# The Hyena filter network's activations with row tiles innermost

## The chip, the cores and the metric

The kernel runs on all 8 cores of one Trainium2 chip, as one program that each core runs on its own data. Each core has TensorE (PE) for matrix products, VectorE (DVE), ScalarE (ACT), GpSimd (POOL) and SyncE (SP), which issues most of the transfers. The metric is the device time of the slowest core, in microseconds (us).

## The reference

The reference is two layers' worth of work of a diffusion backbone on 2,048 latent and 128 context tokens of width 1,024. The change touches one part of it, the Hyena group's long convolutions, whose filters are themselves made by a small network:

```python
def hyena_filter_fft(L, w1, b1, w2, b2, w3, freq):
    ...
    feats = jnp.concatenate([t[:, None], jnp.cos(ang), jnp.sin(ang)], axis=-1)
    h = jnp.sin(fr[0] * (feats @ w1.astype(f32) + b1.astype(f32)))
    h = jnp.sin(fr[1] * (h @ w2.astype(f32) + b2.astype(f32)))
    h = (h @ w3.astype(f32)).reshape(L, HY_ORDER, 2, D_HY)
    ...
    h = h * jnp.exp(-t[:, None] * deltas[None, :])[:, None, None, :]
    h_fwd = h[:, :, 0]
    h_bwd = h[:, :, 1]
    circ = jnp.concatenate([h_fwd, jnp.zeros((1, HY_ORDER, D_HY), f32), h_bwd[:0:-1]], axis=0)
    return jnp.fft.rfft(circ, axis=0)

def fft_long_conv(u, k_f, bias):
    ...
    U = jnp.fft.rfft(u, n=2 * L, axis=1)
    y = jnp.fft.irfft(U * k_f[None], n=2 * L, axis=1)[:, :L]
    return y + u * bias.astype(jnp.float32)
```

The 64 values a position that stand ahead of `w3` are called the hidden activations below. Before and after this lie the shared input projection, an RG-LRU group with gates and scans, the output projection and a gated feed-forward part.

## The kernel before

The program has three stages, each a block of instructions for every engine: `in_proj` (modulation, normalization, the input projection and the RG-LRU group), `hyena` (the long convolutions) and `tail` (output projection and feed-forward part). At the end of a stage all engines meet at a barrier, which shows as a branch that waits. Order inside a stage is the order of the code on each engine, with semaphores between engines; in `hyena` it is written out by hand, in the strings START, FIRST, BOTH and LAST, which name batches: t (taps), g (f_first, the filter's first transform), h (f_second, its second one), r, f, s, b, p, k (the convolution's steps), C (context).

The filter network itself (`mlp`) runs early in `in_proj`. Positions are counted in 34 row tiles of 128: 32 for the latent filter's 4,096 taps, 2 for the context filter's 256. The network works on two halves of 2,176 positions at once, one half on partitions 0 to 63 and one on 64 to 127, so its output stands half by half; SP stores it to the scratch tensor `hidden` in HBM, 64 x 4,352 words, in two transfers (L446).

At the end of `in_proj`, SP loads what the filter needs (`load_filter_inputs`): decay, w3, the first transform's table, and `hidden` back into SBUF. There it is laid out for the taps' product: the hidden activations are the stationary operand, 128 positions at a time, on 64 partitions for the forward taps and on the other 64 for the backward taps; w3 is the moving operand and has both directions' weights on its 128 partitions. Each column of the stationary operand so has 64 live words and 64 zeros. Which half is live depends on the place in the tile: the first 64 columns of a latent tile are forward taps, the last 64 backward taps, and of the two context tiles one is all forward and one all backward. GpSimd fills the zeros with four memsets. SP loads for each direction one transfer with the latent tiles (L407: 64 partitions x 32 tiles x 64 words, so runs of 256 bytes) and one with its context tile (L408: 64 x 128 words). SP then loads the first channel tile's v and several tables (`load_first_turn`), and stores the last results.

In `hyena`, TensorE's first batches are the taps (L1445), four products a batch, each followed by VectorE's product with the decay (L1666) and TensorE's first transform (L1449). ScalarE evicts it into `hy_sent` (L1544), SP sends the eight pieces to HBM (f_first_send, L1348) and fetches them in another order (f_first_fetch, L1339) for the second transform (L1457), which needs all eight. The first fetch also waits for all stores of the stage before. The send of piece j stands ahead of the fetch of piece j - 2 in SP's order.

Of the kernel before, what the change touches and what calls it, by code (L numbers as in the profile page):

```python
# [13 lines left out]
P = 128  # L14
# [12 lines left out]
HY_FH = 64  # L27
# [33 lines left out]
SHIFT1, SCALE1, GATE1, SHIFT2, SCALE2, GATE2 = (KM * j for j in range(N_MOD))  # L61
LAT, CTX = 0, 1

FILLED = {"mlp": 3, "act_c": 5, "hyena": 9}

ADA_EARLY = 2 * D_MODEL
LATE_TILES = N_MOD * KM - ADA_EARLY // P
# [134 lines left out]
def in_proj(nc, sem, d, keep):  # L202


    with ExitStack() as ctx:
# [154 lines left out]
        with nc.Block() as block:  # L360
            @block.sync
            def _(sp):
# [34 lines left out]
                def load_filter_inputs():  # L397

                    loaded = early_loaded["filter"]
                    sp.dma_start(early["decay"], d["decay"][0]).then_inc(loaded, 16)  # L400
                    sp.dma_start(early["w3"], d["mlp_w3"][0].rearrange("p o n -> p (o n)")).then_inc(loaded, 16)
                    sp.dma_start(early["filter_first_table"], d["filter_first_table"]).then_inc(loaded, 16)
                    sp.wait_ge(filled, FILLED["hyena"])
                    for way in range(2):
                        half = slice(way * HY_FH, way * HY_FH + HY_FH)
                        to, of = by_position(early["hidden"][half]), by_position(d["hidden"])
                        sp.dma_start(to[:, 0:32, half], of[:, 0:32, half]).then_inc(loaded, 16)  # L407
                        sp.dma_start(to[:, 32 + way], of[:, 32 + way]).then_inc(loaded, 16)  # L408

                def load_first_turn(names):  # L410

# [524 lines left out]
            def _(pool):  # L936
# [40 lines left out]
                pool.wait_ge(hidden_stored, 32)  # L977

                pool.wait_ge(x_gated, NB * CT)
                upper, lower = by_position(early["hidden"][HY_FH:]), by_position(early["hidden"][:HY_FH])  # L980
                for n, part in enumerate((upper[:, :33, :HY_FH], upper[:, 32, HY_FH:], lower[:, :32, HY_FH:], lower[:, 33])):
                    nc.gpsimd.memset(part, 0.0).then_inc(filled, 1)
                    pool.wait_ge(filled, FILLED["act_c"] + n + 1)
                pool.wait_ge(scanned, 12 * CT)
# [210 lines left out]
def hyena(nc, sem, d, keep, finished):  # L1195


    with ExitStack() as ctx:
# [67 lines left out]
        with nc.Block() as block:  # L1266
# [91 lines left out]
            def _(pe):  # L1358
                def batch(stage, j, ct, order, turn, f_turn):
# [77 lines left out]
                    elif stage == "taps":  # L1437

                        if turn is None and j == 0:
                            pe.wait_ge(filter_loaded, 16 * 7)  # L1440
                        if j == 0 and f_ct(order, turn, ct):
                            pe.wait_ge(w3_loaded, f_ct(order, turn, ct) * 16)
                        for q in range(4):
                            rt = 4 * j + q
                            last = pe.matmul(four(bank)[:, q], hidden[:, rt * P:rt * P + P],  # L1445
                                             w3[:, f_order(order, turn)], start=True, stop=True)
                    elif stage == "f_first":
                        pe.wait_ge(out["taps"], f_turn * 8 + j + 1)
# [25 lines left out]
                    elif stage == "ctx_back":  # L1474
                        pe.wait_ge(out["ctx_forward"], turn + 1)
                        pe.wait_ge(out["ctx_taps"], turn + 1)
                        if turn == 0:
                            pe.wait_ge(ctx_inv_loaded, 16)
                        pe.wait_ge(out["ada_turn"], turn * LATE_PER_TURN + LATE_PER_TURN)
                        for part in range(2):  # L1480
                            last = pe.matmul(ctx_bank[:, 1, :P], ctx_y[:, part], ctx_inv[:, part],
                                             start=(part == 0), stop=(part == 1))
                    elif stage == "ctx_taps":
                        if turn is not None:
                            pe.wait_ge(out["ctx_turn"], turn + 1)
                        for half in range(2):
                            last = pe.matmul(ctx_bank[:, 1, P * half:P * half + P],
                                             hidden[:, POS_LAT + half * P:POS_LAT + half * P + P],
                                             w3[:, f_order(order, turn)], start=True, stop=True)
                    elif stage == "ctx_filter":  # L1490
                        pe.wait_ge(out["ctx_taps"], f_turn + 1)
                        if turn is not None:
                            pe.wait_ge(ctx_biased, turn + 1)
                        else:
                            pe.wait_ge(ctx_fwd_loaded, 16)
                        for part in range(2):
                            for half in range(2):
                                last = pe.matmul(ctx_bank[:, 0, P * part:P * part + P], ctx_fwd[:, half, part],
                                                 ctx_taps[:, half], start=(half == 0), stop=(half == 1))
                    elif stage == "ada":  # L1500
                        pe.wait_ge(ada_loaded[j % 2], turn * 32 + (j // 2 * 16 + 16))
                        if j == 0:
                            pe.wait_ge(out["ctx_forward"], turn + 1)
                        else:
                            pe.wait_ge(out["ada_turn"], turn * LATE_PER_TURN + j)
                        for k in range(KM):
                            group = k % 4
                            q = slice(COND_COLS * group, COND_COLS * group + COND_COLS)
                            last = pe.matmul(ada_sums[q], keep["act_c"][:, k], wada[j % 2][:, k],
                                             start=(k < 4), stop=(k >= 4))  # L1510
                    elif stage == "ada_turn":
                        pe.wait_ge(out["ada"], turn * LATE_PER_TURN + j + 1)
                        last = pe.matmul(ada_turned, ada_rows[:], keep["pick"][:], start=True, stop=True)
                    else:
                        return
# [112 lines left out]
            def _(dve):  # L1628
                def batch(stage, j, ct, order, turn, f_turn):
# [27 lines left out]
                        last.then_inc(biased, 1)  # L1657
                    elif stage == "taps":
                        if turn is None and j == 0:
                            dve.wait_ge(filter_loaded, 16 * 7)  # L1660
                        if j == 0 and f_ct(order, turn, ct):
                            dve.wait_ge(decay_loaded, f_ct(order, turn, ct) * 16)
                        dve.wait_ge(mm[stage], f_turn * 8 + j + 1)
# [636 lines left out]
    return forward.transpose(1, 0, 2, 3), np.stack([back_re, back_im], 1)  # L2300


def filter_tables():

    f32 = np.float32
# [4 lines left out]
    for rt in range(ROW_TILES):  # L2310
        if rt < 32:
            length, n = SEQ_LAT, 64 * (m // 2) + slot_b(rt // 4, m % 2, rt % 4)
        else:
            length, n = SEQ_CTX, 128 * (rt - 32) + m
        pos = np.where(n < length, n, 2 * length - n).astype(f32)
        t = pos / f32(length - 1)
        omega = f32(2.0 * math.pi) * pos / f32(length)
        angle = omega[:, None] * bands[None, :]
        feats[:, rt * P:rt * P + P] = np.concatenate([t[:, None], np.cos(angle), np.sin(angle)], 1).T
        row = np.exp(-t[:, None] * deltas[None, :])  # L2320
        row[n == length] = 0.0
        decay[:, :, rt, :] = row.reshape(P, CT, P).transpose(1, 0, 2)
# [102 lines left out]
def layout(x_prompt, x_sample, state_rglru, c, c_ctx, w_ada, b_ada, g_norm1, g_norm2, w_in, rg_conv_w, rg_conv_b,  # L2425
# [31 lines left out]
        "w_down": units(w_down[0]).reshape(KM, P, 2, HALF_KF, P).transpose(0, 2, 1, 3, 4),  # L2457
        "ident": np.eye(P, dtype=f32), "feats": feats, "decay": decay,
        "filter_first_table": filter_first.astype(f32), "second_table": second.astype(f32), "back1_table": back1.astype(f32),
        "ctx_forward_table": ctx_forward.astype(f32),  # L2460
    }
    params, tail_params = (np.concatenate([parts[name] for name in names if name in parts], 1)
                           for names in (PARAMS, TAIL_PARAMS))
# [29 lines left out]
```

## Time and profile before

| what | value |
|---|---|
| median of the runs | 1400.72 us (3 runs, 1386.09 to 1404.84) |
| the profiled execution | 1403.6 us |
| its span, first to last instruction of the slowest core (core 6) | 1401.8 us |
| spans of the other cores | 1374.9 to 1394.8 us |
| TensorE busy | 1256.7 us, 90% of the span |
| TensorE weight loads busy | 1066.8 us, 76% |
| VectorE, ScalarE, GpSimd busy | 64%, 51%, 29% |

Times in the profile are those of the profiled execution, counted from its first instruction, on core 6. Weight loads (PEld) run beside the products, so the two shares don't add up. A product in 32-bit floats passes twice, so one matmul of the code is two weight loads and two products in the rows.

### The profile page before, as it was taken

To read this page: it belongs to the slowest core of one execution; us is meant where nothing else is said; L and a number is where in the kernel's file an instruction comes from. 1 tells how busy PE (TensorE), PEld (TensorE's weight loads), DVE (VectorE), ACT (ScalarE), POOL (GpSimd) and SP (SyncE) were. 2 spreads that over 40 slices of the span, in tenths; PEclk is the share of its full clock that TensorE was granted. 3 is DMA by queue.
4 is the path that set the end of the run, shared out by engine and by line. 5 is a ranking of instruction groups with operands and counts; after the bars stand their busy time and mean duration, and the time that the engine had idled before them with its cause. 6 is when DMAs were issued, how large, how long until landed. Compare 5 with 4: busy or idle time off the path is not lost. (4 is left out here: it accounts for less than half of the span.)

```text
span 1401.8 us, 21063 instructions; the slowest of 8 cores (1374.9 to 1401.8 us)
## 1 busy us (share of the span) xinstructions
PE 1256.7 (90%) x7984; PEld 1066.8 (76%) x7984; DVE 898.9 (64%) x1460; ACT 712.2 (51%) x1272; POOL 405.9 (29%) x343
## 2 busy tenths in 40 slices
PE   5588999999999986599999998999878989999997
PEld 2376777777777674487869786878768879999996
DVE  5678469469469492445546644565443798999853
ACT  4563551542542742356757674666555445554541
POOL 4354323322332340031313212220214354232211
PEclk9689999999999997799999999999998899999999
DMA  8640021012011059865676857685743332444460
GB/s 262 182 155 31 16 72 69 15 61 73 22 57 63 21 128 266 251 205 182 197 220 194 227 170 222 185 238 152 231 135 98 144 105 88 142 147 151 155 206 33
DMA packets 125460, 195.17 MB, mean 139 GB/s; under 512 B 16622, under 2 KB 87662, under 8 KB 121710
## 3 DMA queue, kind: packets, MB, share of 16 engines
q1 hardware_dynamic: 116720, 158.63, 37.6%
q10 hardware_dynamic: 8640, 35.20, 8.0%
q8 instruction: 64, 1.05, 0.3%
q14 instruction: 36, 0.29, 0.1%
HBM read 146.63 MB, written 46.96 MB: 138 GB/s over the span
## 5 line engine op out<-in xcount | busy, mean ns | idle before, releaser
L1606 POOL TENSOR_TENSOR early<-early,home 128x512 f32<-128x512 f32 x64 | 85.3, 1337 | 312.6 <-ACT early L1554 312.4
L1875 PE MATMUL tail_banks<-tail_in_hi,tail_w_split 128*128 128x272 f32 (+1 forms) x656 | 148.8, 317 | 0.9 <-POOL tail_w_split L2055 0.9
L1055 PE MATMUL in_banks<-xh_rest,in_w_hi 128*128 128x512 f32 (+2 forms) x384 | 138.2, 360 | 0.0
L1055 PE MATMUL in_banks<-xl_rest,in_w_hi 128*128 128x512 f32 (+2 forms) x384 | 135.2, 352 | 0.0
L1055 PE MATMUL in_banks<-xh_rest,in_w_lo 128*128 128x512 f32 (+2 forms) x384 | 135.2, 352 | 0.0
L481 ACT ACTIVATE padded<-in_banks 128x384 f32<-128x384 f32 (+1 forms) x78 | 33.1, 468 | 164.0 <-PE in_banks L1055 74.4
L1875 PEld LDWEIGHTS tail_banks<-tail_in_hi,tail_w_split 128*128 128x128 f32 x656 | 112.6, 189 | 1.1 <-issue 1.0
L1875 PE MATMUL tail_banks<-tail_in_lo,tail_w_split 128*128 128x272 f32 (+1 forms) x328 | 103.9, 317 | 0.0
L1411 PE MATMUL conv_bank<-hy_spectrum,early 128*128 128x128 f32 x512 | 73.5, 296 | 23.1 <-DMA hy_spectrum<-swap_first_dram 21.2
L2146 DVE SCALAR_TENSOR_TENSOR ffn_hidden<-grid,tail_early,ffn_hidden 128x256 f32<-128x256 f32 x176 | 87.3, 496 | 10.5 <-ACT grid L2016 5.0
L1445 PEld LDWEIGHTS filter_bank<-early 128*128 128x128 f32 x512 | 64.8, 197 | 34.0 <-issue 26.8
L1673 DVE COPY home<-filter_bank 64x512 f32<-64x512 f32 x64 | 44.5, 695 | 66.9 <-ACT home L1566 41.2
L1411 PEld LDWEIGHTS conv_bank<-hy_spectrum,early 128*128 128x128 f32 x512 | 66.9, 207 | 26.6 <-issue 23.7
L1666 DVE TENSOR_TENSOR hy_by_channel<-filter_bank,early 128x512 f32<-128x512 f32 x64 | 44.0, 690 | 67.0 <-PE filter_bank L1445 62.0
L1457 PE MATMUL filter_bank<-f_spectrum,early 128*128 128x128 f32 x512 | 66.0, 279 | 20.9 <-issue 19.2
L1457 PEld LDWEIGHTS filter_bank<-f_spectrum,early 128*128 128x128 f32 x512 | 61.4, 194 | 26.0 <-issue 24.3
L1055 PE MATMUL in_banks<-xh_first,in_w_hi 128*128 128x512 f32 x160 | 71.2, 445 | 10.1 <-ACT y_own L489 5.5
L1445 PE MATMUL filter_bank<-early 128*128 128x128 f32 x512 | 69.1, 283 | 12.1 <-PEq L360 11.1
L1055 PEld LDWEIGHTS in_banks<-xl_rest,in_w_hi 128*128 128x128 f32 x384 | 72.3, 188 | 8.7
L1055 PEld LDWEIGHTS in_banks<-xh_rest,in_w_lo 128*128 128x128 f32 x384 | 72.2, 188 | 8.7
L1055 PEld LDWEIGHTS in_banks<-xh_rest,in_w_hi 128*128 128x128 f32 x384 | 72.2, 188 | 8.7
L140 POOL TENSOR_TENSOR in_w_hi<-in_w_whole,zero 128x1024 fp32r<-128x1024 f32 x20 | 46.3, 2316 | 110.4 <-PE in_banks L1055 83.1
(270 smaller groups left out, 3256.1 us busy)
## 6 DMA issues: line engine op xcount, KB each, us to landing
swap_f_first_dram<-hy_sent SPq DMA_DIRECT2D x64, 256.0 KB, 5.5
f_spectrum<-swap_f_first_dram SPq DMA_DIRECT2D x64, 256.0 KB, 4.8
swap_first_dram<-hy_sent SPq DMA_DIRECT2D x64, 256.0 KB, 3.8
hy_spectrum<-swap_first_dram SPq DMA_DIRECT2D x64, 256.0 KB, 4.9
tail_early<-w_up_in SPq DMA_DIRECT2D x29, 512.0 KB, 3.9
in_w_whole<-w_in_in SPq DMA_DIRECT2D x20, 512.0 KB, 3.6
home<-x_rows_in SPq DMA_DIRECT2D x17, 512.0 KB, 7.9
pre_dram<-in_result SPq DMA_DIRECT2D x8, 1088.0 KB, 5.4
```

What stands on the lines that cost most here:

```text
L140: nc.gpsimd.tensor_tensor(wb["hi"][:, u], wb["whole"][:], wb["zero"], ALU.add).then_inc(wb["hi_ready"], 1)
L481: last = nc.scalar.activation(padded[:, to:to + width], bank[:, first:first + width], ACT.Copy)
L1055: last = pe.matmul(by_tile(out, b), weight[:, u, k], in_block(first, rest, b, k), start=(k == 0 and j == 0), stop=(k == KM - 1 and j == 2))
L1411: last = pe.matmul(four(bank)[:, q], second_t[:, g], spectrum[:, g], start=True, stop=True)
L1445: last = pe.matmul(four(bank)[:, q], hidden[:, rt * P:rt * P + P], w3[:, f_order(order, turn)], start=True, stop=True)
L1457: last = pe.matmul(four(bank)[:, q], second_t[:, 4 * j + q], f_spectrum[:, 4 * j + q], start=True, stop=True)
L1606: nc.gpsimd.tensor_tensor(swapped[:, j % 2], swapped[:, j % 2], f_im[:, 4 * j:4 * j + 4], ALU.mult).then_inc(cross_ready, 1)
L1666: nc.vector.tensor_tensor(flat4(taps[:, j % 2]), filtered, flat4(decay[:, 4 * j:4 * j + 4]), ALU.mult).then_inc(out[stage], 1)
L1673: nc.vector.tensor_copy(to[64:128], filtered[64:128])
L1875: last = pe.matmul(out, weight[:, slot, i], value(k), start=(first and i == 0 and j == 0), stop=(final and i == tiles - 1 and j == 2))
L2146: last = nc.vector.scalar_tensor_tensor(out=lat, in0=grid[:, f % 2, dy:dy + OWN_LAT // GRID_W, dx:dx + GRID_W], scalar=tap_weight(f, dy, d ...
```

## The change

Positions in the scratch tensor `hidden` and in SBUF are now ordered with the row tile innermost: position m of tile t stands at m * 34 + t instead of t * 128 + m. The network's input features are laid out so on the host, so its output comes in that order with no work on the chip. The first 64 places of all 34 tiles are then the first 2,176 words of a row, and the last 64 places the other 2,176. To make the context tiles fit the same scheme, each of the two context tiles holds 64 forward and 64 backward taps now (`context_rows`), and the rows of the context's transform table are put in that order on the host.

- The four loads of `hidden` are two, each 64 partitions x 2,176 words, contiguous on both sides.
- GpSimd's four memsets are two, each 64 partitions x 2,176 words, contiguous.
- The stationary operand of the taps' products, latent and context, is read with a step of 34 words (136 bytes) instead of 1.
- The waits on `filled` and `filter_loaded` count fewer arrivals.

```diff
-FILLED = {"mlp": 3, "act_c": 5, "hyena": 9}
+FILLED = {"mlp": 3, "act_c": 5, "hyena": 7}
...
                     for way in range(2):
-                        half = slice(way * HY_FH, way * HY_FH + HY_FH)
-                        to, of = by_position(early["hidden"][half]), by_position(d["hidden"])
-                        sp.dma_start(to[:, 0:32, half], of[:, 0:32, half]).then_inc(loaded, 16)
-                        sp.dma_start(to[:, 32 + way], of[:, 32 + way]).then_inc(loaded, 16)
+                        at = slice(way * POS_HALF, way * POS_HALF + POS_HALF)
+                        sp.dma_start(early["hidden"][way * HY_FH:way * HY_FH + HY_FH, at], d["hidden"][:, at]).then_inc(loaded, 16)
...
-                upper, lower = by_position(early["hidden"][HY_FH:]), by_position(early["hidden"][:HY_FH])
-                for n, part in enumerate((upper[:, :33, :HY_FH], upper[:, 32, HY_FH:], lower[:, :32, HY_FH:], lower[:, 33])):
+                for n, part in enumerate((early["hidden"][HY_FH:, :POS_HALF], early["hidden"][:HY_FH, POS_HALF:])):
                     nc.gpsimd.memset(part, 0.0).then_inc(filled, 1)
...
-                            pe.wait_ge(filter_loaded, 16 * 7)
+                            pe.wait_ge(filter_loaded, 16 * 5)
...
-                            last = pe.matmul(four(bank)[:, q], hidden[:, rt * P:rt * P + P],
+                            last = pe.matmul(four(bank)[:, q], hidden[:, rt:POS:ROW_TILES],
                                              w3[:, f_order(order, turn)], start=True, stop=True)
...
-                                             hidden[:, POS_LAT + half * P:POS_LAT + half * P + P],
+                                             hidden[:, 32 + half:POS:ROW_TILES],
...
+def context_rows(tile):
+
+    m = np.arange(P)
+    return 64 * tile + m % 64 + SEQ_CTX * (m // 64)
...
-            length, n = SEQ_CTX, 128 * (rt - 32) + m
+            length, n = SEQ_CTX, context_rows(rt - 32)
...
-        feats[:, rt * P:rt * P + P] = np.concatenate([t[:, None], np.cos(angle), np.sin(angle)], 1).T
+        feats[:, m * ROW_TILES + rt] = np.concatenate([t[:, None], np.cos(angle), np.sin(angle)], 1).T
```

VectorE's wait on `filter_loaded` changes like TensorE's. No engine's order changes but where loads and memsets fall out.

On SP, at the end of `in_proj`, before the change (`early` is the SBUF region that holds decay, w3, hidden, v and the tables; `filled` is GpSimd's count of memsets):

```order
L400 DMA early<-decay_in 128x4352 [waits in_beside_done,in_block_done]
L401 DMA early<-mlp_w_in 128x256
L402 DMA early<-filter_first_table_in 128x128
L407 DMA early<-hidden_dram 64x32x64 [waits filled]
L408 DMA early<-hidden_dram 64x128
L407 DMA early<-hidden_dram 64x32x64
L408 DMA early<-hidden_dram 64x128
L415 DMA early<-pre_dram 128x2176 [waits in_result_stored]
L415 DMA early<-first_table_in 128x128
```

And with the change, at the same place:

```order
L400 DMA early<-decay_in 128x4352 [waits in_beside_done,in_block_done]
L401 DMA early<-mlp_w_in 128x256
L402 DMA early<-filter_first_table_in 128x128
L406 DMA early<-hidden_dram 64x2176 [waits filled]
L406 DMA early<-hidden_dram 64x2176
L413 DMA early<-pre_dram 128x2176 [waits in_result_stored]
L413 DMA early<-first_table_in 128x128
```

The loads of `hidden` are two in place of four; v (`pre_dram`) and all that follows on SP keeps its order, two issues earlier.

On TensorE, where `hyena` begins, the order with the change is that of before with other line numbers (the barrier, then the taps, the first transform, and the turning of v's rows):

```order
L360 UNCONDITIONAL_BRANCH
L1354 UNCONDITIONAL_BRANCH [waits barrier_Pool_Activation_PE_DVE_SP_release]
L1442 MATMUL filter_bank<-early 128x128 [waits hy_filter_loaded]
L1442 MATMUL filter_bank<-early 128x128 x11
L1446 MATMUL filter_bank<-hy_by_channel,early 128x512 [waits taps_out]
L1389 MATMUL conv_bank<-ident,early 128x128 [waits hy_v_loaded]
```

Nothing moved there: the first product still stands behind the barrier and behind the filter's loads.

## Rows read from the trace of the kernel before

**Rows 1.** TensorE's timeline: start us, us, engine, line, what, [idle before <-releaser].

```profile
521.12 0.40 PE L1055 MATMUL in_banks<-xh_first,in_w_lo 128*128 128x512 f32 x1
532.63 4.73 PE L1445 MATMUL filter_bank<-early 128*128 128x128 f32 x24 [11.12 <-PEq L360]
...
573.83 2.05 PE L1457 MATMUL filter_bank<-f_spectrum,early 128*128 128x128 f32 x8 [19.20 <-issue]
```

**Rows 2.** SP's DMA issues (SPq), timeline, 503 to 600 us.

```profile
509.89 10.99 SPq L408 DMA_DIRECT2D early<-hidden_dram  x1
...
524.55 0.58 SPq L415 DMA_DIRECT2D early<-pre_dram  x1
...
529.99 0.74 SPq L379 DMA_DIRECT2D pre_dram<-in_result  x1
530.77 1.42 SPq L389 DMA_DIRECT2D pre_own_dram<-home  x2
...
538.89 3.38 SPq L1348 DMA_DIRECT2D swap_f_first_dram<-hy_sent  x3
547.55 0.58 SPq L1339 DMA_DIRECT2D f_spectrum<-swap_f_first_dram  x1
...
561.86 1.46 SPq L1348 DMA_DIRECT2D swap_f_first_dram<-hy_sent  x1
567.36 3.48 SPq L1339 DMA_DIRECT2D f_spectrum<-swap_f_first_dram  x3
```

**Rows 3.** VectorE's timeline, end of its last convolution.

```profile
528.39 1.44 DVE L731 SCALAR_TENSOR_TENSOR in_result<-wrapped,params,in_result 128x8 f32<-128x8 f32 x4
```

**Rows 4.** From issue to landing of L389, the last result's two stores.

```profile
DMA to landing us min/median/max: 14.9/15.0/15.2
```

**Rows 5.** Windows of core 6; busy us of each engine, clock, DMA share, GB/s.

```profile
505.00:518.00 13.00, 13.00 (x73) 11.50 (x72) 12.32 (x18) 4.07 (x9) 2.32 (x4) 1.00 0.88 242
518.00:528.00 10.00, 3.52 (x16) 2.49 (x14) 9.87 (x16) 2.83 (x7) 7.47 (x9) 0.91 1.15 173
528.00:539.00 11.00, 6.37 (x35) 5.92 (x36) 3.84 (x8) 0.74 (x2) 1.30 (x2) 0.62 0.98 317
539.00:548.00 9.00, 8.99 (x49) 5.79 (x47) 3.04 (x6) 3.33 (x6) 0.00 (x0) 1.00 0.97 276
548.00:574.00 26.00, 6.80 (x35) 3.76 (x34) 0.87 (x2) 5.45 (x13) 0.00 (x0) 0.67 0.78 234
```

**Rows 6.** DMA packets from 518 to 528 us.

```profile
DMA packets 4628, 1.73 MB, mean 173 GB/s; under 512 B 4208, under 2 KB 4592, under 8 KB 4592
```

**Rows 7.** DMA packets from 74 to 77 us, at the store of the activations.

```profile
DMA packets 203, 1.23 MB, mean 409 GB/s; under 512 B 37, under 2 KB 37, under 8 KB 84
```

**Rows 8.** ScalarE's timeline: evictions for the sends, and its DMA issues (ACTq).

```profile
541.32 0.60 ACT L1544 ACTIVATE hy_sent<-filter_bank 128x512 f32<-128x512 f32 x1 [0.26 <-PE filter_bank L1449]
...
549.95 0.39 ACTq L1310 DMA_DIRECT2D early<-w_ada_late_in  x1
...
550.88 0.60 ACT L1544 ACTIVATE hy_sent<-filter_bank 128x512 f32<-128x512 f32 x1 [0.28 <-PE filter_bank L1449]
...
551.87 2.61 ACTq L1276 DMA_DIRECT2D early<-pre_dram  x1
```

**Rows 9.** Weight loads (PEld) by line: xcount | busy us, mean ns.

```profile
L1445 PEld LDWEIGHTS filter_bank<-early 128*128 128x128 f32 x512 | 64.8, 197 | 34.0 <-issue 26.8 <-DVE hy_by_channel L1666 7.1 <-DVE home L1674 0.2
...
L1427 PEld LDWEIGHTS conv_bank<-ident,hy_by_channel 128*128 128x128 f32 x256 | 32.6, 199 | 3.8 <-ACT hy_by_channel L1557 3.8
...
L1392 PEld LDWEIGHTS conv_bank<-ident,early 128*128 128x128 f32 x64 | 8.6, 197 | 4.0 <-issue 4.0
```

**Rows 10.** Weight loads in a run, timeline of PEld.

```profile
594.45 2.76 PEld L1445 LDWEIGHTS filter_bank<-early 128*128 128x128 f32 x24
...
624.48 1.87 PEld L1427 LDWEIGHTS conv_bank<-ident,hy_by_channel 128*128 128x128 f32 x16 [0.45 <-ACT hy_by_channel L1557]
```

**Rows 11.** GpSimd's timeline behind the memsets.

```profile
518.13 1.20 POOL L986 TENSOR_TENSOR home<-home 128x384 f32<-128x384 f32 x2 [10.64 <-DVE home L773]
```

More of the change, by code:

```diff
@@ L1659, in batch @@
                         if turn is None and j == 0:
-                            dve.wait_ge(filter_loaded, 16 * 7)
+                            dve.wait_ge(filter_loaded, 16 * 5)
                         if j == 0 and f_ct(order, turn, ct):
@@ L2459, in layout @@
         "filter_first_table": filter_first.astype(f32), "second_table": second.astype(f32), "back1_table": back1.astype(f32),
-        "ctx_forward_table": ctx_forward.astype(f32),
+        "ctx_forward_table": np.stack([ctx_forward.transpose(1, 0, 2, 3).reshape(2 * P, 2, P)[context_rows(tile)]
+                                       for tile in range(2)], 1).astype(f32),
     }
```

## The prediction

> **What bounds the kernel now.** I read the busy slices of the page first: TensorE is near full almost everywhere, with one dip a little past a third of the span, where the input projection ends and the Hyena part begins. That is where the edited loads lie, so I went to TensorE's timeline there [rows 1]. It shows two holes. The last projection product starts at 521.12 us and the first filter product ("taps", L1445) at 532.63, after 11.12 us of nothing; some 20 us later TensorE stands still again, for 19.20 us, until the second filter transform (f_second, L1457) at 573.83. Everything later hangs on these products in order, so a microsecond taken out of either hole is a microsecond of the span, as long as nothing else is late at the same place.
>
> Next I asked what ends each hole. The queue of SP's DMA issues [rows 2] shows the hidden activations' loads: the small L408, right behind the first L407, holds SP from 509.89 for 10.99 us. Everything that SP issues later is pushed back: v only goes at 524.55. But the first hole does not end by that. SP's last work of the stage is the store of the last two results, and VectorE finishes the first of them only at 528.39 + 1.44 = 529.83 [rows 3]; SP issues that store at 529.99 and the next two from 530.77 to 532.19 [rows 2]. TensorE is released at 532.63 by the barrier that ends the stage, which needs SP through. The first hole is therefore set by VectorE and three issues, not by the hidden loads: at most 529.99 - 529.83 = 0.16 us of it is theirs.
>
> The second hole is set by transfers. The filter's spectra go out to HBM in eight sends (L1348) and come back in eight fetches (L1339). The first three sends are issued from 538.89; the first fetch only at 547.55 [rows 2]. It waits for the stores of 530 to 532, and these need 14.9 to 15.2 us to land [rows 4], because all DMAs of SP stand in one queue behind a backlog. The windows show it [rows 5]: the DMA engines' share is 0.98 to 1.15 from 518 to 539 and 0.97 to 548, so the queue is full all that time, and from 518 to 528 it moves only 173 GB/s where the next 11 us move 317. The packets say why [rows 6]: 4,208 of the 4,628 packets in the poor stretch are under 512 bytes. The two L407 loads are 2 x 64 x 32 = 4,096 pieces of 256 bytes, 1.05 MB.
>
> **The change, part by part.**
>
> *Hidden loads in two pieces.* The bytes stay 1.11 MB; 4,096 pieces of 256 bytes and 128 of 512 become 128 rows of 8,704 bytes. In 518 to 528 the queue moved 1.73 MB in 10 us. At 317 GB/s, the rate behind it in the same full queue, the same bytes need 5.5 us: 4.5 us less DMA time. At the 242 GB/s of 505 to 518 [rows 5], where other loads were starting, they need 7.1: 2.9 us less. From the other side: without 0.68 MB of other bytes at 317 GB/s (2.1 us) the pieces took 7.9 us, and the earlier store of the same activations, in rows of just 8,704 bytes, shows what such rows can do: from 74 to 77 us 203 packets, of which 119 are 8 KB or larger, moved at 409 GB/s [rows 7], by which 1.11 MB take 2.7 us, 5.2 less. So 2.9 to 5.2; I take 4.5, since the row of 528 to 539 is the same queue at the same place.
>
> The Trainium skill says that a DMA to 64 partitions reaches only 8 of SBUF's 16 ports and measured 196 GB/s for one (SBUF — State Buffer, "Door 1: The DMA port swizzle"). By that figure the estimate would be 1.11 / 0.196 = 5.7 us for the two new loads and a saving of 2.2 us. The row of the store in the same shape runs at 409 and speaks against it, though it goes the other way, from SBUF.
>
> *SP freed.* L408 no longer blocks SP, so v and the tables can be issued several us earlier. That adds no bytes. SP waits for VectorE at 529.83 either way, so TensorE's first product stays at 532.6: 0 us, at most 0.16.
>
> *The first fetch.* The stores and the first send behind them move up by the 4.5 us that the queue gained: 547.55 becomes 543.05. It can't go before the third send, whose data ScalarE has ready at 541.32 + 0.60 = 541.92 [rows 8], plus about 0.6 of issue: 542.5. So 4.5 gained, 5.05 at most.
>
> *The rest of the exchange, to 573.83.* The last send's data are ready at 550.88 + 0.60 = 551.48 [rows 8], long before the last fetches are issued at 567.36 [rows 2], and DMA stood unused for 22% of 548 to 574 (share 0.78 [rows 5]), 5.7 us, as sends and fetches waited for one another. ScalarE's loads for the next steps come at 549.95 and 551.87 [rows 8] whatever this change does, 2 MB that get in between. With a start 4.5 us earlier about four of the transfers (1 MB) are through before them. Bounds: nothing more than the 4.5; or the whole unused share, 5.7, on top. I take 2.5, a little under the middle, since TensorE's pace of the last sends doesn't move. The second hole shrinks by 4.5 + 2.5 = 7.0 us, f_second starts near 566.8.
>
> *The stationary operand with a step of 34 elements.* The taps' 512 loads (L1445) and 32 for the context (8 turns x 2 halves x 2 passes) change from consecutive words to words 136 bytes apart. The trace has its nearest row very near: L1427 turns spectra with the stationary operand taken at a step of 32 (128 bytes), and L1392 at a step of 16: 199 and 197 ns against 197 for L1445 [rows 9]. In a run, 16 loads of L1427 take 1.87 us, 117 ns each, and 24 of L1445 2.76, 115 ns [rows 10]. So 0 to 2 ns x 544 = 0 to 1.1 us, most of it beside the products' streaming; I take 0.
>
> The Trainium skill has a rule against this part: SBUF reads want at least two hits in a line of 16 bytes, and an access that goes to another line each time pays (Advanced Engine Details and Errata, "SBUF Cachelines"). By it every one of these words would pay; the strided rows just named show no such cost.
>
> *Memsets.* Four on GpSimd become two; GpSimd then waits 10.64 us for the scan [rows 11], so nothing comes of it. The two waits count fewer arrivals and the tables are only reordered on the host: nothing.
>
> Sum: 7.0 us. The profiled execution took 1403.6 us (span 1401.8), so 1396.6; it lies 2.9 above the median of the runs, so 1400.72 - 7.0 = 1393.7, said as **1394 us**.
>
> **Rivals.**
>
> *The strided operand costs after all* (slower). A step of 34 words could meet the memory worse than 32 or 16. If each load's pace doubled from 115 ns, 544 x 115 ns = 63 us come on top: 1394 + 63 = 1457. It eats the gain from 7.0 us / 544 = 13 ns a load, and decides for slower by 2% from 35 / 544 = 64 ns. Against it stand the rows of L1427. Chance 0.05.
>
> *The exchange is late anyway.* ScalarE's 2 MB and the last sends are timed by TensorE; if the last fetches still queue behind them, f_second keeps to 572 and the gain is some 2 us: 1399. For it: the last send was issued at 561.86, 10 us after its data were ready [rows 2, 8]. Against it: the queue as a whole has 4.5 us less to do. Chance 0.22.
>
> *The change doesn't do what it says.* Rows to 64 partitions at a time may run at half rate, 317 / 2 = 158 GB/s: 1.11 MB in 7.0 us instead of 7.9, a gain of 1: 1400. The store's 409 GB/s is against it. Chance 0.08.
>
> *The exchange falls into place.* With the sends ahead of ScalarE's loads the unused share goes as well: 5.2 + 5.7 = 11 us, 1390. Chance 0.15.
>
> **How the numbers follow.** Forecast 0.50, rivals 0.05, 0.22, 0.08 and 0.15. All but the first end between 1390 and 1400, while the runs of before alone spread from 1386.09 to 1404.84, 14.6 below their median and 4.1 above. Put around 1393.7 that gives 1379 to 1398; with the cases of little gain (1400) and their own scatter the range is 1379 to 1403. A change under 2% (28 us) can hardly be told from none here, and all cases but the strided one lie inside it: faster by over 2% 0.03, within 0.92, slower 0.05.
>
> **What would show it.** In the changed profile: no issue of SP near 11 us at the hidden loads, and v issued well before 524; hardly any packets under 512 bytes from 518 to 528 and some 300 GB/s there; the first taps product still 11 us after the last projection product; the first fetch near 543 and the second hole near 12 us; L1442 (the taps' new line) at 197 ns a load. The forecast is wrong if the taps' loads take longer by tens of ns, if the second hole stays at 19 us, or if the later waits for the spectra, which differ between cores, grow by what was gained.

## The result, and the profile after

| what | before | after |
|---|---|---|
| median of the runs | 1396.3 us (4 runs beside the changed kernel) | 1446.73 us (4 runs, 1441.41 to 1539.4) |
| ratio after / before | | 1.0352, 95% interval 1.0244 to 1.0459: slower |
| the profiled execution | 1403.6 us | 1441.41 us |
| its span, slowest core | 1401.8 us (core 6) | 1439.6 us (core 4) |
| spans of all cores | 1374.9 to 1401.8 us | 1427.4 to 1439.6 us |

The change costs 3.5%, about 49 us, where 7 us of gain were forecast; the time lies 10 us under the first rival's 1457. In some executions of any of these kernels the cores of one die show a lower granted clock and take longer; the ratios leave those out, and where too few others were left no ratio is given.

**The first hole and the exchange.** TensorE's timeline of the kernel after, core 4, with the columns of [rows 1]:

```profile
529.94 6.08 PE L1442 MATMUL filter_bank<-early 128*128 128x128 f32 x24 [10.06 <-PEq L360]
...
571.66 2.04 PE L1454 MATMUL filter_bank<-f_spectrum,early 128*128 128x128 f32 x8 [13.07 <-issue]
```

SP's issues of the same stretch, which answer to [rows 2] (L406 is the hidden loads, L413 v and the tables, L379 and L389 the last stores, L1345 the sends, L1336 the fetches):

```profile
507.61 1.11 SPq L406 DMA_DIRECT2D early<-hidden_dram  x2
510.74 0.33 SPq L413 DMA_DIRECT2D early<-pre_dram  x1
...
528.23 0.32 SPq L379 DMA_DIRECT2D pre_dram<-in_result  x1
528.59 0.91 SPq L389 DMA_DIRECT2D pre_own_dram<-home  x2
...
537.54 4.42 SPq L1345 DMA_DIRECT2D swap_f_first_dram<-hy_sent  x3
542.14 0.59 SPq L1336 DMA_DIRECT2D f_spectrum<-swap_f_first_dram  x1
...
555.51 0.32 SPq L1345 DMA_DIRECT2D swap_f_first_dram<-hy_sent  x1
555.87 12.13 SPq L1336 DMA_DIRECT2D f_spectrum<-swap_f_first_dram  x3
```

And the windows, for [rows 5], with the packets of 518 to 528 us, for [rows 6]:

```profile
505.00:518.00 13.00, 13.00 (x70) 11.18 (x70) 12.58 (x20) 2.42 (x8) 2.00 (x4) 1.00 0.99 273
518.00:528.00 10.00, 1.88 (x9) 1.17 (x7) 9.89 (x13) 2.83 (x7) 7.34 (x8) 0.82 1.00 288
528.00:539.00 11.00, 9.06 (x38) 8.61 (x39) 2.27 (x5) 1.08 (x2) 0.00 (x0) 0.70 1.02 314
539.00:548.00 9.00, 8.98 (x31) 6.53 (x31) 2.08 (x3) 2.39 (x4) 0.00 (x0) 1.00 0.65 203
548.00:574.00 26.00, 12.93 (x56) 9.32 (x58) 1.81 (x3) 6.30 (x15) 0.00 (x0) 0.77 0.69 212
```

```profile
DMA packets 567, 2.88 MB, mean 288 GB/s; under 512 B 79, under 2 KB 281, under 8 KB 281
```

All this went much as the prediction said. SP's long issue is gone (1.11 us for both loads, where one issue held it for 10.99), v goes at 510.74 instead of 524.55, 79 packets are under 512 bytes instead of 4,208, and the queue moves 288 GB/s where it moved 173. The first hole stays at 10 us, the first fetch goes 5.4 us earlier. In 548 to 574 TensorE is busy 12.93 us, twice the 6.80 of before, since its batches now run later into that window (56 products for 35), although they began earlier: that is the first sight of the other matter, and it is why the second hole looks short here.

**The taps.** Weight loads by line after, for [rows 9] (L1442 the taps, L1424 and L1389 the transposes, L1484 the context's taps):

```profile
L1442 PEld LDWEIGHTS filter_bank<-early 128*128 128x128 f32 x512 | 130.4, 339 | 30.2 <-issue 21.3 <-DVE hy_by_channel L1663 6.6 <-DVE home L1671 0.2
...
L1424 PEld LDWEIGHTS conv_bank<-ident,hy_by_channel 128*128 128x128 f32 x256 | 33.2, 199 | 3.8 <-ACT hy_by_channel L1554 3.8
...
L1484 PEld LDWEIGHTS ctx_bank<-early 128*128 128x128 f32 x32 | 8.9, 332 | 2.4 <-issue 1.7
L1389 PEld LDWEIGHTS conv_bank<-ident,early 128*128 128x128 f32 x64 | 8.9, 202 | 4.2 <-issue 4.2
```

One taps load took 197 ns and takes 339; the transposes, with their steps of 32 and 16, stay at 199 and 202. Loads overlap one another, so the busy time is less than count times mean: the 512 loads fill 130.4 us where they filled 64.8, 255 ns each instead of 127. A run of three batches' products, before and then after, shows the same pace from TensorE's side (columns of [rows 1]): 118 ns a product before, 250 after.

```profile
594.56 2.84 PE L1445 MATMUL filter_bank<-early 128*128 128x128 f32 x24
```

```profile
595.13 6.00 PE L1442 MATMUL filter_bank<-early 128*128 128x128 f32 x24
```

VectorE's product with the decay shows who waits for it: group, xcount | busy us, mean ns | idle before it and what ended it, before and then after.

```profile
L1666 DVE TENSOR_TENSOR hy_by_channel<-filter_bank,early 128x512 f32<-128x512 f32 x64 | 44.0, 690 | 67.0 <-PE filter_bank L1445 62.0 <-PE filter_bank L1449 4.8
```

```profile
L1663 DVE TENSOR_TENSOR hy_by_channel<-filter_bank,early 128x512 f32<-128x512 f32 x64 | 44.2, 690 | 119.3 <-PE filter_bank L1442 105.4 <-PE filter_bank L1446 14.0
```

**Where the 49 us lie.** By the run, a load costs 132 ns more: 512 x 132 ns = 67.6 us, and the 32 of the context 8.9 - 4.8 = 4.1 us of load time (4.8 was their busy time before), 71.7 in all. The 64 taps loads of the first channel tile stand ahead of f_second; their 64 x 132 ns = 8.4 us fell in large part into the second hole. On the mean of the cores that hole is 13.4 us in place of 17.5, and from the first taps product to f_second's first the cores take 42.1 us in place of 39.6. From f_second's first product to the first work of the last stage they took 501.6 us before and 550.5 after: 48.9 us more. The stage behind it takes 311.5 and 312.6. So of the 71.7 us 49 lengthen the stretch behind f_second and 2 to 3 the one ahead of it; the other 20 filled time in which TensorE had stood idle.

### The profile page after: what moved, and what is told of

It is laid out like the page before. It is cut to its first block and busy times, and to the rows that moved or that the text cites. A ratio compares the mean times of both kernels' runs of the same rounds, so it can differ in the third digit from the quotient of the medians.

```text
span 1439.6 us, 21059 instructions; the slowest of 8 cores (1427.4 to 1439.6 us)
## 1 busy us (share of the span) xinstructions
PE 1318.7 (92%) x7984; PEld 1132.8 (79%) x7984; DVE 900.9 (63%) x1460; ACT 713.1 (50%) x1272; POOL 405.0 (28%) x341
## 5 line engine op out<-in xcount | busy, mean ns | idle before, releaser
L1442 PEld LDWEIGHTS filter_bank<-early 128*128 128x128 f32 x512 | 130.4, 339 | 30.2 <-issue 21.3
L1442 PE MATMUL filter_bank<-early 128*128 128x128 f32 x512 | 132.3, 407 | 10.1 <-PEq L360 10.1
L1541 ACT ACTIVATE hy_sent<-filter_bank 128x512 f32<-128x512 f32 x64 | 38.1, 597 | 97.2 <-PE filter_bank L1446 96.7
L1640 DVE TENSOR_TENSOR hy_spectrum<-hy_spectrum,early 128x512 f32<-128x512 f32 x64 | 56.7, 886 | 33.1 <-POOL early L1603 32.6
```

The source lines that it names most:

```text
L1442: last = pe.matmul(four(bank)[:, q], hidden[:, rt:POS:ROW_TILES], w3[:, f_order(order, turn)], start=True, stop=True)
L1541: nc.scalar.activation(sent[:, j].rearrange("p q c -> p (q c)"), filtered, ACT.Copy).then_inc(out[stage], 1)
L1640: nc.vector.tensor_tensor(spectrum[:, 4 * j:4 * j + 4], spectrum[:, 4 * j:4 * j + 4], swapped[:, j % 2], ALU.add).then_inc(slots_ready, 1)
```

## The experiments

The theory after the result: each ordinary weight load pays for words that lie far apart, so the step alone makes the loss, and the loads' new layout alone would be a small gain. Rivals: the loss comes from the loads or the waits (where the zeros and the live words now lie, the order of arrival); the cost belongs to the step of 34 and not to 32 or 16, as the prediction's first rival had it; or transposes pay as little as their rows say and ordinary loads would too.

**The two parts apart.** The first kernel keeps the two contiguous loads and the two memsets and reads the stationary operand consecutively; the taps' products so take other positions than their own.

```diff
-                            last = pe.matmul(four(bank)[:, q], hidden[:, rt:POS:ROW_TILES],
+                            last = pe.matmul(four(bank)[:, q], hidden[:, rt * P:rt * P + P],
```

> The changed kernel with its two contiguous loads and two memsets, but the taps' stationary operand read in consecutive words as before (so the taps' values are in the wrong order; the work is the same). Theory A, the step of the stationary operand is all that costs: a weight load of the taps back at about 192 ns, from the second filter transform to the tail about 502 us as before, and a gain at the start of the Hyena part, ratio to before 0.992 to 0.999 (1385 to 1395 us where before has 1396). Rival B, the new loads or the changed traffic make the later turns slower: ratio above 1.02, weight loads at 192 ns all the same.

Measured: a median of 1397.04 us against 1402.17, ratio 0.9951, interval 0.9917 to 0.9985; in the taps' lines 197 ns a load:

```profile
L1442 PEld LDWEIGHTS filter_bank<-early 128*128 128x128 f32 x512 | 65.1, 197 | 32.2 <-issue 24.6 <-DVE hy_by_channel L1663 7.1 <-DVE home L1671 0.5
```

The second kernel is the one before with the step alone, on the old layout, so with other positions again.

```diff
-                            last = pe.matmul(four(bank)[:, q], hidden[:, rt * P:rt * P + P],
+                            last = pe.matmul(four(bank)[:, q], hidden[:, rt:POS:ROW_TILES],
```

> The kernel before, with its four loads in small pieces, but the taps' stationary operand read with a step of 34 words (wrong order of values, same work). Theory A: weight loads of the taps about 340 ns, about 250 ns apart in a run, 544 of them; about 49 us more from the second filter transform to the tail and a few more at the start, ratio 1.035 to 1.045. Rival B (the loads cost, not the step): ratio within 0.005 of 1.

Measured: ratio 1.0309, interval 1.0238 to 1.0379, from executions of 1439.52 and 1451.76 us, and

```profile
L1445 PEld LDWEIGHTS filter_bank<-early 128*128 128x128 f32 x512 | 130.3, 339 | 30.9 <-issue 22.1 <-DVE hy_by_channel L1666 6.6
```

The step alone makes the loss, to the nanosecond of the load: its ratio is a little under the 1.035 to 1.045 that was expected, but its interval holds the 1.0352 of the whole change. The layout of the loads alone is a small gain. The rival that blames the loads falls.

**Which step costs.** The kernel before, with another step for each of the eight channel tiles' taps: 1, 2, 3, 4, 8, 16, 32 and 33 words (L1446, L1448, ... L1460 in that order). The products take other words than theirs.

```diff
-                            last = pe.matmul(four(bank)[:, q], hidden[:, rt * P:rt * P + P],
+                            if f_turn == 0:
+                                last = pe.matmul(four(bank)[:, q], hidden[:, rt:rt + 128:1], ...
+                            elif f_turn == 1:
+                                last = pe.matmul(four(bank)[:, q], hidden[:, rt:rt + 255:2], ...
...
```

> The kernel before, where each of the eight turns of the taps reads its stationary operand with another step: 1, 2, 3, 4, 8, 16, 32, 33 words (wrong order of values). Theory A1, lines of 16 bytes: steps 1 and 2 at about 192 ns, 3 partly, 4 and more at 340. Theory A2, the cost grows with the step: 192 to 340 in a slope. Rival T, only steps that are no power of two cost, since the transposes with steps 16 and 32 show 194 to 196: 1, 2, 4, 8, 16, 32 at 192 and 3 and 33 at about 340. Rival U, ordinary products pay at every step and transposes at none: all but step 1 at 340.

Measured: 1432.17 us as the median of two executions. Weight loads by line, busy us and mean ns of one:

```profile
L1454 PEld LDWEIGHTS filter_bank<-early 128*128 128x128 f32 x64 | 16.0, 332 | 2.6 <-issue 1.5 <-DVE hy_by_channel L1680 0.8
L1452 PEld LDWEIGHTS filter_bank<-early 128*128 128x128 f32 x64 | 15.7, 326 | 2.7 <-issue 1.5 <-DVE hy_by_channel L1680 0.8
L1460 PEld LDWEIGHTS filter_bank<-early 128*128 128x128 f32 x64 | 15.5, 323 | 2.7 <-issue 1.5 <-DVE hy_by_channel L1680 0.8
L1458 PEld LDWEIGHTS filter_bank<-early 128*128 128x128 f32 x64 | 14.8, 310 | 2.7 <-issue 1.5 <-DVE hy_by_channel L1680 0.8
L1456 PEld LDWEIGHTS filter_bank<-early 128*128 128x128 f32 x64 | 14.7, 309 | 2.7 <-issue 1.5 <-DVE hy_by_channel L1680 0.8
L1450 PEld LDWEIGHTS filter_bank<-early 128*128 128x128 f32 x64 | 12.0, 261 | 2.8 <-issue 1.9 <-DVE hy_by_channel L1680 0.8
...
L1446 PEld LDWEIGHTS filter_bank<-early 128*128 128x128 f32 x64 | 9.6, 234 | 12.4 <-issue 11.6 <-DVE hy_by_channel L1680 0.8
L1448 PEld LDWEIGHTS filter_bank<-early 128*128 128x128 f32 x64 | 8.2, 197 | 1.5 <-DVE hy_by_channel L1680 0.8 <-issue 0.5 <-DVE home L1688 0.2
```

The group of step 1 stands right behind the first hole, after 11.14 us in which TensorE did nothing, and the granted clock in its first 4 us was 0.50, the lower level (1.2 GHz); that lifts its mean to 234 ns, its median is 192. Step 2 is nearly free (197), step 3 costs half (261), step 4 all of it (326), and from there on it hardly changes: 332 at 8, 309 at 16, 310 at 32, 323 at 33. That is theory A1. For an ordinary load 16 and 32 cost most of what 34 does (339); that 34 meets the memory worse than they do, the prediction's first rival, makes up only some 29 of the 142 ns. The Trainium skill's rule is that reads want two hits in each line of 16 bytes (Advanced Engine Details and Errata, "SBUF Cachelines"); this row of steps agrees with it: two words in a line at step 2, one at step 4 (16 bytes). The Trainium skill also says that one can stride for free up to 4 words of fp32 (SBUF — State Buffer, the note on SBUF cachelines under "Door 1: The DMA port swizzle"); at 4 words the load took 326 ns here, so the measurement decides for 2.

**Why the transposes misled.** Same words, same step of 32, but as an ordinary product with the identity instead of a transpose:

```diff
-                            last = pe.transpose(four(bank)[:, q], flat[:, g:4096:32], ident[:])
+                            last = pe.matmul(four(bank)[:, q], flat[:, g:4096:32], ident[:], start=True, stop=True)
```

> The kernel before, where the 256 transposes of the pairs (stationary operand with a step of 32 words) are written as ordinary products with the identity matrix: the same words are read, in two passes each. Theory P, the transposes' weight loads are of another kind and say nothing of the products': 512 loads at about 313 ns, as the products with step 32 showed in the steps run, in place of 256 at 194. Rival Q, the place in memory or the pattern around it makes the difference: 512 loads at about 194.

Measured: 1474.36 us in the one execution, and for the line that had 256 loads of 199 ns [rows 9]:

```profile
L1427 PEld LDWEIGHTS conv_bank<-ident,hy_by_channel 128*128 128x128 f32 x512 | 115.3, 312 | 3.8 <-ACT hy_by_channel L1557 3.8
```

The loads double in number, since an ordinary product in 32-bit floats passes twice, and each now takes 312 ns, the 310 of step 32 above. So the same words at the same step cost a transpose's load 199 ns and an ordinary one 312.

That does not make a transpose's load free of the step. The trace of the kernel before has transposes of consecutive words too: the context's, L1465, which read the same two tiles as L1392. Of the view of [rows 9]:

```profile
L1392 PEld LDWEIGHTS conv_bank<-ident,hy_z 128*128 128x128 f32 x64 | 8.2, 196 | 2.9 <-issue 2.9
...
L1465 PEld LDWEIGHTS ctx_bank<-ident,hy_z 128*128 128x128 f32 x4 | 0.6, 146 | 0.0
L1465 PEld LDWEIGHTS ctx_bank<-ident,early 128*128 128x128 f32 x4 | 0.6, 144 | 0.0
```

A transpose's load takes 144 to 146 ns for consecutive words and 196 to 199 at steps of 16 and 32, some 50 ns more; an ordinary load takes 192 and 312, 120 more. So the equal numbers of [rows 9], 199 and 197 against 197, are a coincidence of two kinds: a strided transpose takes about what a consecutive ordinary load does. No run changed a transpose's step alone, so its 50 ns rest on these rows; why it starts lower and pays less stays open. The Trainium skill's advice to do a transpose as a transpose and not as a product (Perfetto Trace Analysis, "Transposes") has its price here: 115.3 - 32.6 = 82.7 us more load time for 256 of them at a step of 32.

**The change without its loss.** Two ways to keep the loads in longer runs and the operand consecutive, or nearly so; in both the memsets and the host's order of positions change to match. In the first, SP loads contiguously into a spare region (without waiting for the memsets) and ScalarE copies each half into the row tiles:

```diff
-                        sp.dma_start(early["hidden"][way * HY_FH:way * HY_FH + HY_FH, at], d["hidden"][:, at]).then_inc(loaded, 16)
+                        sp.dma_start(early["gates"][way * HY_FH:way * HY_FH + HY_FH], d["hidden"][:, at]).then_inc(loaded, 16)
...
+                    nc.scalar.activation(by_position(early["hidden"][half])[:, :, half],
+                                         early["gates"][half].rearrange("p (t n) -> p t n", n=HY_FH), ACT.Copy)
```

> Contiguous loads into a buffer that is free at that time (the place of the gates), and two copies of ScalarE that put the 64-word pieces into row tiles of consecutive words, so the stationary operand is read as before; same result as the reference asks for. ScalarE stands idle from about 524 to 538 us, so two copies of some 2 us fit ahead of the barrier at 530. Theory A with the forecast's gain of the loads: ratio 0.993 to 0.998, 1387 to 1393 us. Rival C, the loads' gain is lost in the exchange: 0.998 to 1.002. If the copies come late and hold the barrier: 1.002 to 1.005.

Measured: a median of 1396.59 us, ratio 0.9961, interval 0.9934 to 0.9987. ScalarE's timeline has the copies before the first taps:

```profile
525.53 4.04 ACT L673 ACTIVATE early<-early 64x2176 f32<-64x2176 f32 x2 [2.79 <-DMA early<-hidden_dram]
```

In the second, two row tiles are interleaved, so the step is 2 and the loads run in 512 bytes:

```diff
-                            last = pe.matmul(four(bank)[:, q], hidden[:, rt:POS:ROW_TILES],
+                            last = pe.matmul(four(bank)[:, q], hidden[:, rt // 2 * 256 + rt % 2:rt // 2 * 256 + rt % 2 + 255:2],
```

> The layout of the change with two row tiles interleaved in place of 34: the stationary operand is read with a step of 2 words, and the two loads move runs of 512 bytes; same result. From the steps run a load costs 197 ns, 5 more than before, and 122 instead of 115 ns apart in a run: 544 x 7 = 4 us at most. Theory L1, runs of 512 bytes move as fast as long rows: ratio 0.995 to 1.000. Rival L2, they are as slow as runs of 256: 0.999 to 1.004.

Measured: a median of 1392.58 us against 1400.24, ratio 0.9963, interval 0.9933 to 0.9994:

```profile
L1443 PEld LDWEIGHTS filter_bank<-early 128*128 128x128 f32 x512 | 68.1, 202 | 33.7 <-issue 26.7 <-DVE hy_by_channel L1664 6.8 <-DVE home L1672 0.2
```

Both beat the kernel before by 0.4% and the changed one by nearly 4%; a step of 2 costs 5 ns a load (202 for 197). The runs of 512 bytes are not as good as long rows in its profile: the two loads hold SP for 7.17 us, and from 518 to 528 the queue moves 220 GB/s, between the 173 of before and the 288 of the change.

**Where the rest of the exchange's gain went.** The forecast put f_second 7 us earlier. In the kernel with the loads alone the hole is 16.3 us on the mean of the cores, 17.5 before, and f_second starts at 568.6, 570.9 before; 1.5 us of that is an earlier start of the first taps (529.9 for 531.3). From the first taps to f_second the cores take 38.7 us with the loads alone, 37.2 with the copies and 39.6 interleaved; with the old loads they take 39.6, and 40.9 and 39.0 in the profiles of the steps and of the products. So with the loads alone the exchange gains about 1 us, no more than these profiles differ by, and where the timed 0.4% or 0.5% of the three kernels lie is not shown. The slowest core's transfers of 545 to 574 us, in the kernel with the loads alone, show what holds the last fetches (KB each, median us from issue to landing):

```profile
early<-pre_dram ACTq DMA_DIRECT2D x1, 1088.0 KB, 16.3
...
swap_f_first_dram<-hy_sent SPq DMA_DIRECT2D x3, 256.0 KB, 15.6
early<-w_ada_late_in ACTq DMA_DIRECT2D x1, 512.0 KB, 8.8
wada_late<-w_ada_late_in ACTq DMA_DIRECT2D x1, 512.0 KB, 14.4
```

The last sends take 15.6 us to land beside ScalarE's 2 MB. To test that, ScalarE's batch L2 goes behind h0 and L1 to the end of START, first on the kernel with the copies:

```diff
-START = in_order("t0 t1 t2 g0 r0 t3 g1 g2 t4 g3 g4 t5 t6 g5 C1 t7 g6 r1 L2 g7 f0 L1 f1 f2 C4 f3 r2 h0 L0 f4 f5 h1 r3 "
-                 "f6 h2 h3 f7 h4 h5 h6 h7")
+START = in_order("t0 t1 t2 g0 r0 t3 g1 g2 t4 g3 g4 t5 t6 g5 C1 t7 g6 r1 g7 f0 f1 f2 C4 f3 r2 h0 L2 L0 f4 f5 h1 r3 "
+                 "f6 h2 h3 f7 h4 h5 h6 h7 L1")
```

> The staged loads, and ScalarE's first loads for the next steps (two pieces of late modulation weights and the first gates, 2.1 MB) moved behind the first product of the second filter transform, so that they don't share the DMA engines with the exchange of the filter's spectra. Theory X, these loads are what kept the second hole long when the hidden loads got shorter: f_second starts 4 to 7 us earlier than with staged loads alone (562 to 565 us), ratio 0.990 to 0.995. Rival Y, the exchange is bound by its own chain of landings: f_second stays at 567, ratio 0.995 to 0.999.

Measured: ratio 1.0126, interval 1.0037 to 1.0216, from executions of 1406.04 and 1423.66 us, above what either theory had. The same move on the kernel before:

> The kernel before with only ScalarE's loads moved, as in the run above. Theory X: f_second at 565 to 568 us in place of 571, ratio 0.994 to 0.998. Rival Y: 0.998 to 1.002. If the moved loads come too late for their users: above 1.002.

Measured: no ratio. The profiled execution took 1395.7 us, another 1391.25; f_second starts at 558.2 on the mean, earlier than theory X had it, with holes of 5.8 to 8.9 us, not 17.5. Both versions that promised most then ran, the move on the interleaved kernel,

> Interleaved pairs of row tiles (step 2), with the second loader's batch moved behind h0 and its last one to the end, in time as the moved batches alone are run below. Theory X (ScalarE's loads keep the second hole long): f_second starts near 555 to 559 us, a second hole of 5 to 9 us, and the time falls by what is not lost later, up to 12 us against the interleaved kernel (0.996 of the kernel before), so a ratio of 0.987 to 0.996. Rival Y (what the hole gives back is lost where the moved loads are then waited for): the hole shrinks alike, the ratio is 0.997 to 1.010. The taps' weight loads near 200 ns by both.

and once more the move on the kernel before, which is the same kernel as in the last run:

> The kernel before with the same two batches moved. Theory X: second hole of 6 to 9 us, ratio 0.990 to 0.998. Rival Y: the hole shrinks and the ratio is 0.998 to 1.012. Beside the interleaved kernel it also shows what the loads in longer runs are worth once the hole is short: 3 to 5 us by the forecast's count of the loads, 0 if the hole had been their only cover.

Measured: for the interleaved one no ratio either (profiled execution 1385.41 us); for the kernel before with the move 1.0176, interval 1.0069 to 1.0284, above both theories again; the ratio fits executions of 1407.87 and 1425.51 us, and the profiled one took 1387.68. f_second on the slowest core of each profile, interleaved first:

```profile
557.86 2.05 PE L1455 MATMUL filter_bank<-f_spectrum,early 128*128 128x128 f32 x8 [6.55 <-issue]
```

```profile
561.64 2.04 PE L1457 MATMUL filter_bank<-f_spectrum,early 128*128 128x128 f32 x8 [10.26 <-issue]
```

On the mean of the cores the holes are 7.0 and 9.0 us, and f_second starts at 558.4 and 559.5. That ScalarE's loads kept the hole long is shown by three profiles of two kernels: it shrinks by 8 to 10 us with them gone, with the old hidden loads and with the interleaved ones. The time is another matter. From f_second to the last stage these two take 505 us, and the earlier profile of the second one 508.8, where the kernel before took 501.6, so a part is given back. Two of the measured ratios lie above 1, but each rests on two executions, and the three fastest of the kernel before with the move took 1387.68, 1391.25 and 1395.7 us. Whether the move costs later what it gains here stays open.

## Why the prediction was right and where it failed

**The step that failed** is "the stationary operand with a step of 34 elements": "0 to 2 ns x 544 = 0 to 1.1 us", taken as 0, because "the trace has its nearest row very near". It measured 142 ns a load (339 for 197) and 132 in the pace of a run, 71.7 us of TensorE's time and 49 of the span. The row was near in step and in tile but not in kind: L1427 and L1392 are transposes, and the product in their place took 312 ns. The prediction set a strided transpose beside a consecutive ordinary load. Beside a consecutive transpose (L1465, 144 to 146 ns, in the same trace) its two rows show some 50 ns for the step; an estimate from them, 50 ns x 544 = 27 us, would have been four times the forecast gain. A sign of it stood in view: those lines have one load per matmul of the code (256 for 256), the taps have two, so they are not the same operation. The Trainium skill's rule of two hits in a line (Advanced Engine Details and Errata, "SBUF Cachelines"), which the prediction weighed and set aside on the strength of those rows, was right.

**The rival** carried the mechanism's cost and sign, and its size came out near: it doubled the pace from 115 ns to 230 and got 63 us; 250 were measured, 9 us more in all, and some 20 of the 71.7 us filled time that was idle anyway, for which it had allowed nothing. That the two misses have opposite signs is luck. Its reason, that 34 might meet the memory worse than 32 or 16, holds for a small part only (339 ns for 310): all from 4 words on cost about alike. Its chance, 0.05, was too small for a step that no ordinary load of the trace had.

**The hidden loads**: right in kind. Their small pieces are gone and 518 to 528 runs at 288 GB/s, so 1.73 MB would need 6.0 us instead of 10, an estimate of 4.0 saved, inside the 2.9 to 5.2. The rival of half rate for 64 partitions didn't come: the queue ran at 273 and 288 GB/s in the two windows that held them. The two loads, one to each half of the partitions, were in flight together; what one alone would do no run here shows.

**SP freed**: right. SP issues v 14 us earlier and the first hole stays, 10.4 us on the mean of the cores before and 10.0 after. That the first taps start 2.4 us earlier after (528.9 for 531.3 on the mean) is because the projection ends 2 us earlier in that execution; it did so in the profiles with the old loads too (518.5 for 520.9 in the first profile of the kernel before with the moved batches), so it isn't the change's.

**The first fetch**: forecast 543.05, measured 542.14, and 541.90 and 543.07 in the kernels with the loads alone and with the copies; this was in part luck. Of the 5.4 us on the core shown 2.7 are the earlier start of the first taps (529.94 for 532.63). Counted from there, on the mean of the cores, the fetch goes after 14.2 us before, 12.2 after and 12.5 with the loads alone: some 2 us are the queue's, where 4.5 were forecast.

**The rest of the exchange**: missed in size. In place of a hole of 12 us the loads alone left 16.3; the forecast's 7.0 us were 2.3 at f_second, and 0.9 without the earlier start of the taps. The second rival, that the last sends would queue beside ScalarE's loads, describes it, with its 2 us. The timed gain of that kernel is 0.49% of 1402.17 = 6.9 us, but its interval, 2.1 to 11.6 us, holds both the forecast and the rival, so the time alone can't choose; the profiles speak for the rival.

**Memsets and tables**: nothing came of them.

## What to carry to other kernels

Before an operand's layout is changed to please a transfer, price how each engine reads it: here some 4 us of DMA time, of which about 1 came through to f_second, were bought with some 130 ns on each of 544 weight loads. A row of the trace stands for another only if it is the same operation, not just the same step and shape; a count that differs (one load per matmul or two) is a warning. To read the price of a step off a trace, set a strided row beside a consecutive row of the same operation. A middle layout can keep both: interleaving two tiles kept the step at 2, which costs 5 ns a load, and the loads in runs twice as long.

## What the runs showed of the hardware that was not expected

- A 128 x 128 load of ordinary 32-bit weights takes 192 ns at step 1, 197 at 2, 261 at 3 and 309 to 339 at 4 to 34 words; from 4 words on the distance hardly matters.
- Transposes' loads take 144 to 146 ns for consecutive words and 196 to 202 at steps of 16 and 32; as products, the words at step 32 take 312.
- 128 rows of 8,704 bytes, 64 partitions at a time, are issued by SP in 1.11 us, where the pieces of 256 bytes had held it for 10.99 us and those of 512 bytes hold it for 7.17.
